# A mixture-of-experts block: rows gathered for two experts at a time from split parts, gates from one product per tile, loop written out

## The diff under test

- The normalised rows are split once into fp32r parts `hn_hi` and `hn_lo` (new items HS.0 and HS.1 ahead of the router's RT.0 and RT.1). Rows are gathered from these parts, with `sel` holding the columns of two experts (256 wide), four fp32r products per block of 128 columns. The first pair is gathered whole at the start; each later pair in two halves, one in each of two experts' chunk 3. The gathered columns go to one of two buffers in turn.
- The transposes of `rowsel` and the products with the shares become one fp32r product per tile of `rowsel` with 130 columns: an identity and the expert's share in two parts. ScalarE copies the first 128 columns to `selT`; VectorE adds up the other columns to the gate.
- The hardware loops over experts in the programs of TensorE, ScalarE and VectorE are written out; the loop that issues the weights' DMAs stays a loop.

The diff, cut to its core:

```diff
-RT.0 RT.1
+HS.0 HS.1 RT.0 RT.1
...
+            rows = [nc.sbuf_tensor("hn_hi0", [P, D], F32R), nc.sbuf_tensor("sel", [P, T, 2 * P], F32R),
+                    nc.sbuf_tensor("rowsel", [P, T, P], F32R), nc.sbuf_tensor("ident_share", [P, T, P + 2], F32R),
+                    nc.sbuf_tensor("share_parts", [P, E, T, 2], F32R)]
...
+        xT_pair = ((hnT_hi, hnT_lo), (xU_hi, xU_lo))
...
+        GW = P + 2
+
+        def rows_of(e):
+
+
+            return (e + 2, e // 2 + 1, e % 2) if e < E - 2 else None
+
+        first_banks = [x_bank, [tr_bank, sel_bank]]
...
-                lhs = [[v[:, k, :] for k in range(KT)] for v in (xT_hi, xT_lo)]
-
-                def expert_rows(n):
-
-
-                    pe.wait_ge(sel_ready[half], n)
-                    for i in range(2):
-                        for k in range(4):
-                            for t in range(T):
-                                c = (4 * i + k) * P
-                                last = pe.matmul(x_bank[i][:, k * P:(k + 1) * P], hn[:, t, c:c + P], sel[:, t, :],
-                                                 start=(t == 0), stop=(t == T - 1))
+                lhs = [[[v[:, k, P * (e % 2):P * (e % 2) + P] for k in range(KT)] for v in xT_pair[e // 2 % 2]]
+                       for e in range(E)]
+
+                def pair_rows(pair, i, banks):
+
+                    pe.wait_ge(sel_ready[half], pair + 1)
+                    for b in range(2):
+                        for k in range(2):
+                            c = (4 * i + 2 * b + k) * P
+                            for m in range(2 * T):
+                                v = (hn_hi, hn_lo)[m % 2][m // 2]
+                                last = pe.matmul(banks[b][:, k * 2 * P:(k + 1) * 2 * P], v[:, c:c + P], sel[:, m // 2, :],
+                                                 start=(m == 0), stop=(m == 2 * T - 1))
                         last.then_inc(xt_done[half], 1)
...
-                    if j == NCH and more:
-                        pe.wait_ge(xT_ready[half], n * 2 + 2)
+                    if j == NCH and rows_of(n - 1):
+                        pe.wait_ge(xT_ready[half], 2 * rows_of(n - 1)[0] + 2)
+                    rows = lhs[n - 1 if j < NCH else n] if ahead else None
                     if ahead:
                         pe.wait_ge(silu_ready[half], step)
-                        columns(part, shift, [lhs], gate_bank)
+                        columns(part, shift, [rows], gate_bank)
                         part += 4
                     turn(half, step - 1, 0, tr_bank)
                     if ahead:
                         pe.wait_ge(hid_ready[half], step)
-                        columns(part, shift, [lhs], up_bank)
+                        columns(part, shift, [rows], up_bank)
                         part += 4
-                    if j == ROWS_AT and more:
-                        expert_rows(n + 1)
+                    if j == ROWS_AT and rows_of(n - 1):
+                        pair_rows(*rows_of(n - 1)[1:], x_bank)
                     if j == GATES_AT:
                         pe.wait_ge(rowsel_ready[half], n)
-                        transposes(sel_bank, [rowsel[:, t, :] for t in range(T)])
                         for t in range(T):
-                            last = pe.matmul(sel_bank[:, T * P:T * P + 1], rowsel[:, t, :], share_in[:, t:t + 1],
-                                             start=(t == 0), stop=(t == T - 1))
+                            last = pe.matmul(sel_bank[:, t * GW:(t + 1) * GW], rowsel[:, t, :], ident_share[:, t, :],
+                                             start=True, stop=True)
                         last.then_inc(rowsel_turned[half], 1)
...
-                expert_rows(1)
+                if half == 0:
+                    pe.wait_ge(hn_split, T)
+                for i in range(2):
+                    pair_rows(0, i, first_banks[i])
                 for i in range(4):
-                    if i % 2 == 0:
-                        pe.wait_ge(xT_ready[half], 1 + i // 2)
+                    pe.wait_ge(xT_ready[half], 1 + i)
                     part_ready(part0 + i)
-                    part_product(part0 + i, 2 * i, lhs, gate_bank[0], i == 0, i == 3).then_inc(part_used, 1)
-                columns(part0 + 4, 0, [lhs], up_bank)
+                    part_product(part0 + i, 2 * i, lhs[0], gate_bank[0], i == 0, i == 3).then_inc(part_used, 1)
+                columns(part0 + 4, 0, [lhs[0]], up_bank)
                 for j, n, step, part, shift, ahead, more in opening(half):
...
-                with pe.Fori(0, E - 1) as e:
+                for e in range(E - 1):
...
+                    elif name == "HS":
+                        t = item[1]
+                        act.wait_ge(normed, norm_count(("ffn", 1), t))
+                        copy(hn_hi[t], hn[:, t, :]).then_inc(hn_hi_ready, 1)
...
-                def rows_taken(n):
-                    for i in range(2):
-                        act.wait_ge(xt_done[half], n * 2 + (i - 1))
-                        copy(xT_hi[:, 4 * i:4 * i + 4, :], x_bank[i].rearrange("p (k s) -> p k s", k=4)) \
+                def rows_taken(step, pair, i, banks=x_bank):
+                    for b in range(2):
+                        k = 4 * i + 2 * b
+                        act.wait_ge(xt_done[half], 2 * step + b + 1)
+                        copy(xT_pair[pair % 2][0][:, k:k + 2, :], banks[b].rearrange("p (k s) -> p k s", k=2)) \
                             .then_inc(xT_hi_ready[half], 1)
...
-                        copy(selT[:, :, :], sel_bank[:, 0:T * P].rearrange("p (t n) -> p t n", t=T))
-                        copy(gate, sel_bank[:, T * P:T * P + 1]).then_inc(selT_ready[half], 1)
-                    if j == NCH - 1 and more:
-                        act.wait_ge(part_used, shift + used_up(part + 7))
-                        rows_taken(n + 1)
+                        copy(selT[:, :, :], sel_bank[:, 0:T * GW].rearrange("p (t n) -> p t n", t=T)[:, :, 0:P]) \
+                            .then_inc(selT_ready[half], 1)
+                    if j == NCH - 1 and rows_of(n - 1):
+                        rows_taken(*rows_of(n - 1))
...
-                        act.wait_ge(selT_ready[half], n)
+                        act.wait_ge(gate_ready[half], n)
...
+                    elif name == "HS":
+                        t = item[1]
+                        dve.wait_ge(hn_hi_ready, t + 1)
+                        dve.tensor_tensor(hn_lo[t], hn[:, t, :], hn_hi[t].bitcast(F32), ALU.subtract).then_inc(hn_split, 1)
...
+                def rows_taken(step, pair, i, banks=x_bank):
+                    hi, lo = xT_pair[pair % 2]
+                    for b in range(2):
+                        k = 4 * i + 2 * b
+                        dve.wait_ge(xT_hi_ready[half], 2 * step + b + 1)
+                        dve.tensor_tensor(lo[:, k:k + 2, :], banks[b].rearrange("p (k s) -> p k s", k=2),
+                                          hi[:, k:k + 2, :].bitcast(F32), ALU.subtract).then_inc(xT_ready[half], 1)
+
+                def of_expert(table, e):
+
+                    return table[:, e, :].unsqueeze(2).to_broadcast([P, T, P])
+
+                def find_rows(pair):
+
                     for i in range(2):
-                        dve.wait_ge(xT_hi_ready[half], 2 * n + (i - 1))
-                        dve.tensor_tensor(xT_lo[:, 4 * i:4 * i + 4, :], x_bank[i].rearrange("p (k s) -> p k s", k=4),
-                                          xT_hi[:, 4 * i:4 * i + 4, :].bitcast(F32), ALU.subtract) \
-                            .then_inc(xT_ready[half], 1)
-
-                def of_expert(table, e):
-
-                    v = table[:, e, :] if isinstance(e, int) else table[:, bass.ds(e, 1), :].rearrange("p a t -> p (a t)")
-                    return v.unsqueeze(2).to_broadcast([P, T, P])
-
-                def find_rows(e):
-
-                    return dve.tensor_tensor(sel, of_expert(place, e), bc(slots[:, half, :], [P, T, P]), ALU.is_equal)
+                        last = dve.tensor_tensor(sel[:, :, i * P:(i + 1) * P], of_expert(place, 2 * pair + i),
+                                                 bc(slots[:, half, :], [P, T, P]), ALU.is_equal)
+                    return last
 
                 def find_gates(e):
-                    v = share[:, e, :] if isinstance(e, int) else share[:, bass.ds(e, 1), :].rearrange("p a t -> p (a t)")
-                    dve.tensor_copy(share_in, v)
-                    dve.tensor_tensor(rowsel, of_expert(place, e), bc(slots[:, half, :], [P, T, P]), ALU.is_equal) \
+                    dve.tensor_copy(ident_share[:, :, P:GW], share_parts[:, e, :, :])
+                    dve.tensor_tensor(rowsel[:, :, :], of_expert(place, e), bc(slots[:, half, :], [P, T, P]), ALU.is_equal) \
                         .then_inc(rowsel_ready[half], 1)
...
-                    if j == ROWS_AT and more:
-                        find_rows(e + 1).then_inc(sel_ready[half], 1)
```

(56 more changed lines are left out.)

## The computation

```python
def swiglu(h, wg, wu, wd):
    return (jax.nn.silu(h @ wg) * (h @ wu)) @ wd

def moe_ffn(h, router, wg, wu, wd):
    ...
    logits = (hf @ router).astype(jnp.float32)
    top_val, top_idx = lax.top_k(logits, MOE_TOP_K)
    gates = jax.nn.softmax(top_val, axis=-1)
    combine = jnp.sum(jax.nn.one_hot(top_idx, MOE_EXPERTS, dtype=jnp.float32) * gates[..., None], axis=1)
    out = jnp.zeros_like(hf)
    for e in range(MOE_EXPERTS):
        out = out + combine[:, e:e + 1].astype(h.dtype) * swiglu(hf, wg[e], wu[e], wd[e])
    return out.reshape(b, s, d)
```

## Baseline

| | |
|---|---|
| median of 3 runs | 1617.63 us (1617.4 to 1618.18) |
| profiled execution: its own time | 1613.17 us |
| its span | 1611.1 us |
| busy, share of the span | PE 97%, weight loads 79%, VectorE 78%, ScalarE 64%, GpSimd 4% |
| chain that ended last | PE 95%, DVE 3%, ACT 1%, issue 1% |
| weights' DMA queue (q1) | 428.01 MB, 73.4% of 16 engines' span |
| instruction queues (q8, q14) | 33 packets with 0.54 MB and 23 with 0.19 MB |
| instructions | 20849 |

### Its profile

How to read it: one execution, slowest core, us unless ns; L and a number is a source line. 1 busy time by engine, 2 the same in 40 slices (tenths; PEclk the granted TensorE clock), 3 DMA queues, 4 the chain that set the end, 5 groups by cost and what they waited for, 6 DMA issues and landing times.

```text
span 1611.1 us, 20849 instructions
## 1 busy us (share of the span) xinstructions
PE 1569.2 (97%) x7246; PEld 1270.4 (79%) x7246; DVE 1261.6 (78%) x1550; ACT 1035.2 (64%) x1334; POOL 58.6 (4%) x128
## 2 busy tenths in 40 slices
PE   7989999999999999999999999999999999999996
PEld 6867788887786788888888888888888888888885
DVE  6477655555557779889899899899899889889995
ACT  5445544443345357777787687787778678678774
POOL 2200000000212000000000000000000000000000
PEclk9978999999997799999999999999999999999999
DMA  7502545453351139999999999899899899999992
GB/s 280 191 1 105 211 174 184 181 190 133 118 187 56 54 138 382 339 353 363 335 354 359 326 352 363 319 355 368 326 351 366 320 359 361 348 325 369 357 359 93
DMA packets 181784, 431.10 MB, mean 268 GB/s; under 512 B 3808, under 2 KB 10336, under 8 KB 181728
## 3 DMA queue, kind: packets, MB, share of 16 engines
q1 hardware_dynamic: 180720, 428.01, 73.4%
q10 hardware_dynamic: 1008, 2.36, 0.4%
HBM read 429.31 MB, written 1.05 MB: 267 GB/s over the span
## 4 chain that ended last, share of the span: by engine, by line
PE 95%; DVE 3%; ACT 1%; issue 1%; POOL 0%; DMA 0%; DVEq 0%; SPq 0%; POOLq 0%
PE pair L802 49%; PE work L802 32%; PE pair L867 3%; PE work L778 3%; PE work L1042 2%; PE pair L778 2%; PE work L940 2%; PE work L789 1%; PE work L1056 0%; PE work L1057 0%; DVE arena L1485 0%; DMA h<-in_x 0%; PE pair L870 0%; DVE hnT_lo L1434 0%; DVE arena L1502 0%
## 5 line engine op out<-in xcount | busy, mean ns | idle before, releaser
L1426 DVE TENSOR_TENSOR w_lo<-ring,w_hi 128x1024 fp32r<-128x1024 f32 (+3 forms) x810 | 965.2, 1213 | 215.9 <-ACT w_hi L1137 210.1
L1137 ACT ACTIVATE w_hi<-ring 128x1024 fp32r<-128x1024 f32 (+3 forms) x810 | 844.5, 1053 | 348.7 <-PE pair L802 176.4
L802 PE MATMUL pair<-w_hi,hnT_hi 128*128 128x512 f32 x1120 | 448.1, 400 | 2.9 <-DVE hnT_lo L1434 2.6
L802 PE MATMUL pair<-w_hi,hnT_lo 128*128 128x512 f32 x1120 | 442.4, 395 | 0.0
L802 PE MATMUL pair<-w_lo,hnT_hi 128*128 128x512 f32 x1120 | 442.3, 395 | 0.0
L802 PEld LDWEIGHTS pair<-w_hi,hnT_hi 128*128 128x128 f32 x1120 | 210.3, 188 | 51.6 <-DVE hnT_lo L1434 3.5
L802 PEld LDWEIGHTS pair<-w_hi,hnT_lo 128*128 128x128 f32 x1120 | 210.3, 188 | 51.3
L802 PEld LDWEIGHTS pair<-w_lo,hnT_hi 128*128 128x128 f32 x1120 | 210.4, 188 | 47.9
L802 PE MATMUL work<-w_hi,hidT_hi 128*128 128x512 f32 x552 | 219.5, 398 | 2.6 <-DVE hidT_lo L1673 1.4
L802 PE MATMUL work<-w_hi,hidT_lo 128*128 128x512 f32 x552 | 218.2, 395 | 0.0
L802 PE MATMUL work<-w_lo,hidT_hi 128*128 128x512 f32 x552 | 218.2, 395 | 0.0
(11 more groups left out here) (184 smaller groups left out, 1093.0 us busy)
## 6 DMA issues: line engine op xcount, KB each, us to landing
ring<-in_moe_w_gate SPq DMA_DIRECT2D x56, 2048.0 KB, 8.9
ring<-in_moe_w_up SPq DMA_DIRECT2D x56, 2048.0 KB, 9.1
ring<-in_moe_w_down SPq DMA_DIRECT2D x56, 2048.0 KB, 8.4
ring<-in_dense_w_gate SPq DMA_DIRECT2D x7, 2048.0 KB, 7.8
ring<-in_dense_w_up SPq DMA_DIRECT2D x7, 2048.0 KB, 7.7
ring<-in_dense_w_down SPq DMA_DIRECT2D x7, 2048.0 KB, 7.8
ring<-in_w_in SPq DMA_DIRECT2D x4, 2048.0 KB, 9.6
ring<-in_w_out SPq DMA_DIRECT2D x4, 2048.0 KB, 9.5
```

Of the source, the lines that this page charges most:

```text
L802: mm = pe.matmul(b, lhs[x_part][k + kk], w[w_part][:, kk, :], start=(first and kk == 0 and i == 0), stop=(last and kk == 1 and i == 2))
L1137: return act.activation(o, i, ACT.Copy)
L1426: dve.tensor_tensor(lo, raw, hi.bitcast(F32), ALU.subtract).then_inc(lo_done, 1)
```

## Measured

The kernel now needs 0.82% less time.

The changed kernel takes 1601.43 us (median of 4 runs, 1598.53 to 1603.65) against 1617.52 us (1612.8 to 1618.18) of the kernel before beside it: a ratio of 0.9918, 95% interval 0.9899 to 0.9938. Faster, and the forecast of 1604 us (1599 to 1612) holds it.

What follows compares the result with a forecast made beforehand. TensorE was taken to bound the kernel throughout the experts. Gathers and gates save 16 us, the start costs 2.5 us, so about 13.5 us come off: 1604 us, 1599 to 1612 us 8 times in 10.

Steps and rivals of the forecast that it cites:

- TensorE is the bound, so time taken from it comes off the end: Experts: TensorE is busy for all of a 119 us stretch, so time spared there shortens the kernel if weights keep up.
- Six half gathers of 1.9 us for seven of 3.57 us save 13.5 us: TensorE's gathers inside the experts: seven total 25 us before, six half gathers 11.5 us after, saving 13.5 us.
- The gates save about 2.5 us: Experts' gates on TensorE: two 130-column matmuls need 0.2 to 0.45 us instead of 0.59 plus 0.08 us; eight save 2.5 us.
- The start costs about 2.5 us: Ahead of the experts: a first gather for two experts and the splitting of rows together cost 2.5 us.
- Splitting the rows: Ahead of the router: four more operations on ScalarE and VectorE, partly under TensorE's work, cost 1 us.
- The gather with its evacuations: At the start: the first gather, with two experts' rows and four instead of two evacuations, adds 1 to 2 us.
- DMA may eat the gain: Weights' DMA in the experts: share already 0.97 at 353 GB/s; a shorter expert asks one to two per cent more.
- The way to a slower kernel, late instructions of the written-out loop at 4 us an expert, 1632 us: Seven experts: fresh instructions late through crowded DMA stall TensorE, adding 28 us, 1632 us; chance of slower 0.08.

## Review

### Why the prediction was right

**The main cause: TensorE sets the pace of all eight experts, and gathering an expert's rows takes it 1.90 us instead of 3.58 us, because fp32r parts and two experts to a matmul came together.** With the gather alone put back to plain f32 in the changed kernel, still in pairs, the stretch from the router to the end grew from 1022.9 to 1032.9 us, 10.0 of the 14.0 us that the change takes off it, and the kernel's median was no longer measurably different from before (ratio 0.9988, interval 0.9973 to 1.0003; by the stretch it was still 4.1 us shorter). With the parts kept but one expert's 128 columns to a matmul, the gather took 3.57 us, which gave back 10.0 us, and with 9.7 us more lost at the start, at the low clock (0.50, or 1.2 GHz), the kernel was slower than before (ratio 1.0039). What an expert's gather costs TensorE inside the experts, in the four combinations:

| | one expert, 128 columns | two experts, half the blocks of each, 256 columns |
|---|---|---|
| plain f32 | 3.58 us | 3.46 us |
| fp32r parts | 3.57 us | 1.90 us |

Neither half of the change shortens the gather by itself by more than 0.12 us.

Point by point, the steps of the prediction:

- **TensorE is the bound, so time taken from it comes off the end.** Right. In the changed kernel it is busy for all of a 119 us stretch inside the experts at the full clock, as before, and the time from one expert's gates to the next's fell from 126.75 us (682.9 to 1443.4 for six) to 124.68 us (683.4 to 1306.8 for five), 2.07 us; the gather's 1.68 us and the gates' 0.45 us make 2.13 us. Behind the first expert product TensorE waits for 2.5 us in all, the same two waits in both kernels.
- **Six half gathers of 1.9 us for seven of 3.57 us save 13.5 us.** Right: 1.90 us each, 13.7 us saved. The step that carried it was that a 256-column matmul costs half of a 512-column one (0.12 of 0.23 us; measured 0.119 us). The rows it was read from held no matmul of 256 columns, so it was an assumption, and it held with little to spare: at 128 columns it would have given 0.06 us, and 0.112 us was measured.
- **The gates save about 2.5 us.** The direction was right, the size too small: two matmuls of 130 columns take 0.22 us, at the low end of the 0.2 to 0.45 us assumed, and eight experts save 3.6 us. This is read from the rows before and after; no run put the gates back alone.
- **The start costs about 2.5 us.** Right in sum, 2.87 us, wrong in its parts. Splitting the rows was put at 1 us, partly hidden; it is on the path nearly whole. VectorE does the two subtractions (2.44 us) ahead of the router's small operations, TensorE then waits 2.4 us for these, and without the split the first gather begins 2.28 us earlier (7.72 us behind the router's transpose instead of 10.00 us). The gather with its evacuations was put at 1 to 2 us; it takes 0.27 us more than before (5.93 against 5.66 us), because 32 fp32r matmuls stand where 32 f32 records stood and either takes 0.21 us at the low clock, 0.11 to 0.12 us at the full clock, and the first product follows the last matmul of the gather without a wait for the evacuations. The wider search for the rows adds the remaining 0.3 us (0.76 instead of 0.43 us on VectorE).
- **DMA may eat the gain.** It did not. The weights' rate rose from 353 to 357 GB/s at a share of 0.97 both times, and ScalarE's waits for weights in the experts (668 to 1500 us) were 14.2 us before and 13.4 us after.
- **The way to a slower kernel, late instructions of the written-out loop at 4 us an expert, 1632 us.** It did not come. With the loop alone written out in the kernel before, the instruction queues moved 1.25 MB instead of 0.73 MB, TensorE showed no idle time in the experts, and the time stayed (ratio 0.9996, interval 0.9981 to 1.0011). Writing it out was free and, by itself, worth nothing.

The sum of 13.5 us saved met 14.04 us from the router on; two errors, 1.1 us too little for the gates and 0.4 us too little for the start, went against each other. That the forecast of 1604 us lies 2.6 us above the measured 1601.43 us is no finer a test: 2 us of it come from steps in the time of both kernels that arise ahead of the changed code.

The fp32r gather gets no shorter below 256 columns, but the rows speak against a trait of the split parts. At the full clock plain f32 records of one column in the gates before, and of 8 columns in the router, also stand 0.112 us apart; at the low clock it is 0.213 us for 8-column f32 records, 128-column f32 records, and fp32r matmuls of 128 and of 256 columns. What all of these have in common is a 128 x 128 weight load of their own for each. Left open: whether the load or another fixed cost of the pair sets this floor. No run has several matmuls on one load.

### What to carry to other kernels

Where one engine is busy without a gap, count its time per instruction from start to start and change what that sum is made of; here the gathers and gates, some 36 of TensorE's 1569 us, were worth 14 us. Two halves of a change can each be worth next to nothing alone: splitting f32 into fp32r parts paid only where a matmul had enough columns (256 here, where 128 brought nothing), because a matmul with its own weight load took 0.11 us at the full clock however few its columns; so look for neighbours that can share one before splitting. Work put ahead of a serial stretch, like the split ahead of the router, is paid nearly in full (2.3 of 2.4 us here) even where the engine that does it is idle for a fifth of the kernel.

### What the runs showed of the hardware

- A matmul with its own 128 x 128 weight load, at the full clock, from start to start: fp32r 0.112 us at 128 columns, 0.109 us at 130 (two in 0.22 us), 0.119 us at 256, 0.233 us at 512. Plain f32 stands as two records, each 0.112 us at 128 columns (3.58 us for 32) and 0.216 us at 256 (3.46 us for 16), so 0.22 and 0.43 us a matmul. Records of one column and of 8 columns took 0.112 us too. So 0.11 us was the least in both types, reached by f32 at 128 columns and nearly reached by fp32r at 256. At the low clock (0.50) the least was 0.213 us, the same for 8 and 128 columns of f32 and for 128 and 256 of fp32r.
- The Trainium skill, "TensorE: Matmul & The Clock Gate", section "LDWEIGHTS (loading the stationary operand)", puts a load at its columns divided by 1.2, in ns: 107 ns for 128 columns. The 0.109 to 0.112 us at the full clock agree with a matmul that waits for its load. At the low clock the 128-column matmuls came every 0.213 us, twice that, so there the measured figure differs and decides; no run shows the load by itself.
- The Trainium skill, "TensorE: Matmul & The Clock Gate", section "Back-to-back issue gap", gives about 81 ns for a stream of loads and matmuls of 128 columns. No fp32r matmul here came near: 112 ns.
- The granted clock was 0.50 to 0.51 (1.2 GHz) as the first gather began, in the kernel before, the changed one and both variants of its gather, behind a stretch in which TensorE had small f32 products and, in the changed kernel and its 128-column variant, a wait of 2.4 us. It rose to 2.4 GHz 4.4 us into the plain f32 gather of 128 columns of the kernel before, and 4.6 us into the changed kernel's fp32r gather of 256 columns. With fp32r matmuls of 128 columns it stayed at 0.50 through the 13.69 us of the gather, in which TensorE was busy without a gap, and rose 4.6 us after the 512-column matmuls had begun. Why it stayed low there is open. Against the changed kernel that variant lost 7.7 us up to the first expert product and 2.0 us on the ten matmuls behind it (0.43 instead of 0.23 us each); without these 9.7 us it would not have been slower than the kernel before, from which it is 5.8 us away.
